# Prompt's attention: values of two key blocks on half the array's columns each, softmax sums on GpSimd

**Trace summary.** The page is one execution under the profiler, slowest core; times in us unless marked ns, Lnnn a source line. Parts: engine busy times, 40 slices in busy tenths (PEclk is TensorE's granted clock), DMA queues, the critical chain, the costliest instruction groups (busy, mean ns, idle before and its releaser), DMA issues. The chain is left out here.

```text
span 3780.1 us, 54535 instructions
## 1 busy us (share of the span) xinstructions
PE 3628.9 (96%) x20888; PEld 3168.6 (84%) x20888; DVE 1616.7 (43%) x3505; ACT 1170.0 (31%) x2318; POOL 336.5 (9%) x416
## 2 busy tenths in 40 slices
PE   8999999899999999998879999999999999999998
PEld 8999999777777677776668889999999999888886
DVE  4000277755544544444544444444444444432222
ACT  5122222333333333332223333333333333321111
POOL 3000000211211111121200000000000000000000
PEclk9999999999999999999979999999999999999999
DMA  4212322312221022015443421111111111432222
GB/s 157 70 62 65 83 70 70 86 31 48 48 60 41 25 58 51 17 57 178 159 153 123 128 70 47 46 46 46 46 46 46 46 46 35 153 126 81 81 81 68
DMA packets 328019, 278.90 MB, mean 74 GB/s; under 512 B 97106, under 2 KB 292802, under 8 KB 326781
## 3 DMA queue, kind: packets, MB, share of 16 engines
q1 hardware_dynamic: 318207, 258.03, 23.0%
q0 software_dynamic: 5216, 18.23, 1.4%
q10 hardware_dynamic: 4416, 0.14, 0.1%
HBM read 190.70 MB, written 85.65 MB: 73 GB/s over the span
## 5 line engine op out<-in xcount | busy, mean ns | idle before, releaser
L2624 PE MATMUL bank<-ffn_hn_hi,ffn_w_parts 128*128 128x436 f32 (+1 forms) x3520 | 986.4, 361 | 2.1 <-ACTq L2731 2.1
L2624 PEld LDWEIGHTS bank<-ffn_hn_hi,ffn_w_parts 128*128 128x128 f32 x3520 | 661.3, 188 | 38.8 <-issue 2.4
L2624 PE MATMUL bank<-ffn_hn_lo,ffn_w_parts 128*128 128x436 f32 (+1 forms) x1760 | 634.1, 360 | 0.0
L416 PE MATMUL bank<-in_xh,in_wh 128*128 128x436 f32 (+1 forms) x1280 | 357.5, 360 | 2.3 <-DVE in_wh L634 2.3
L2624 PEld LDWEIGHTS bank<-ffn_hn_lo,ffn_w_parts 128*128 128x128 f32 x1760 | 330.8, 188 | 19.3
L2658 PE MATMUL bank<-ffn_down_wa,ffn_g_hi 128*128 (+1 forms) x1224 | 329.0, 391 | 4.0 <-DVE ffn_g_lo L2953 3.9
L2760 ACT COPY ffn_raw<-bank 128x436 f32<-128x436 f32 (+1 forms) x220 | 110.3, 501 | 704.3 <-PE bank L2624 649.7
L1552 PE MATMUL bank<-heads_p_pT,heads_p_v 128*65 128x512 f32 (+3 forms) x640 | 286.4, 529 | 10.3 <-issue 9.8
L2887 DVE TENSOR_SCALAR ffn_hist<-ffn_raw 128x2 f32 (+2 forms) x264 | 45.1, 171 | 547.3 <-ACT ffn_acc L2764 544.5
L2658 PEld LDWEIGHTS bank<-ffn_down_wa,ffn_g_hi 128*128 128x128 f32 x1224 | 229.8, 188 | 53.5 <-DVE ffn_down_wa L2950 3.3
L1609 ACT ACTIVATE heads_p_pT<-bank 128x512 f32<-128x512 f32 (+1 forms) x320 | 170.1, 533 | 271.6 <-PE bank L1537 170.1
(11 more groups left out here) (419 smaller groups left out, 6231.2 us busy)
## 6 DMA issues: line engine op xcount, KB each, us to landing
ffn_w<-in_w_up_dram SPq DMA_DIRECT2D x44, 512.0 KB, 5.0
ffn_g_raw<-scratch_g SPq DMA_DIRECT2D x110, 192.0 KB, 2.3
scratch_g<-ffn_acc SPq DMA_DIRECT2D x88, 218.0 KB, 2.0
heads_s_k<-in_cache_fox_k_dram SPq DMA_DIRECT2D x8, 2048.0 KB, 13.6
heads_s_v<-in_cache_fox_v_dram SPq DMA_DIRECT2D x8, 2048.0 KB, 8.3
heads_d_qkvT<-scratch_gch SPq DMA_DIRECT2D x17, 768.0 KB, 5.6
ffn_y<-in_w_down_dram SPq DMA_DIRECT2D x22, 512.0 KB, 3.4
scratch_gch<-in_work SPq DMA_DIRECT2D x48, 218.0 KB, 1.9
```

The lines of the kernel that those rows point to most:

```text
L416: mm = pe.matmul(bank[:, 4 + i % 2, 0:wide], a[:, k, :], b[:, k, col:col + wide], start=(k == 0 and m == 0), stop=(k == KD - 1 and m == 2))
L2624: mm = pe.matmul(bank[:, pair(n) + e, 0:width], w_parts[a][:, part, e, k, :], x[:, k, cols], start=(k == 0 and m == 0), stop=(k == KD - 1 ...
```

**Timings so far.**

| | before |
|---|---|
| median of 3 | 3784.72 us (3778.65 to 3788.28) |
| profiled execution, its span | 3781.76 us, 3780.1 us |
| TensorE busy | 3628.9 us, 96% |
| VectorE, ScalarE, GpSimd busy | 43%, 31%, 9% |
| value products of the prompt, first and last start | 764.9 and 1712.1 us |
| TensorE busy in 1000 to 1250 us, 1250 to 1500 us | 237.39, 234.88 us; granted clock 1.00 |
| TensorE busy in 1850 to 1900, 1900 to 1950, 1950 to 1985 us | 44.31, 48.10, 15.77 us; granted clock 0.97, 0.73, 0.71 |
| GpSimd busy in 764 to 1714 us, sum of its four stretches | 150.53 us |

**Reference program.**

```python
def fox_block(qi, cq, qpos, k, v, ck):
    logits = jnp.einsum('bqhd,bkhd->bhqk', qi, k) * FOX_DIM ** -0.5
    logits = logits + cq[..., :, None] - ck[..., None, :]
    logits = jnp.where(mask, logits, -jnp.inf)        # key position <= query position
    p = jax.nn.softmax(logits, axis=-1)
    return jnp.einsum('bhqk,bkhd->bqhd', p, v)
...
proj = rmsnorm(x, norm_mix_w) @ w_in                  # q, k, v, forget values; q, k, v and gates of the delta rule
mix = concat([o_fox, o_gdn]); h = x + mix @ w_o       # then the gated convolutional feed-forward layer
```

**Change tried.** Value products are issued once for two key blocks: the even block on the output partitions 0 to 63, the odd one on 64 to 127. The column of ones is gone; GpSimd adds the exponentials of a group's blocks into `acc`, and `turn_out` gets the sums by a product with a column of ones. In place of the transposes `turn_out` multiplies by `fold` (two stacked identities), which turns and adds the two halves. `pT` has four buffers, and an exponential waits for the products and for the adds that read its buffer. `acc` and `oT` lie in space lent from the delta rule's `S_s`, whose load waits for the prompt's end. Planned times: the key columns cost 1.81e-3 instead of 2.65e-3 and `SPEED` is 0.58, GpSimd's delta-rule work is given planned times and is woven with the adds, and the sample's last output is planned 10.2 us later. `top_parts` has one buffer instead of two.

```diff
@@ -881,6 +881,7 @@
                 self.load_gates(sp, t + 1)
                 load_z(t + 1)
             if t == NC - 2:
+                sp.wait_ge(self.prompt.s["row_free"], len(self.prompt.uses))
                 sp.dma_start(self.S_s[:].rearrange("p b h n -> p (b h) n"),
                              io["state_gdn"][0].rearrange("b h k n -> k (b h) n")).then_inc(s["state_loaded"], 16)
         yield self.last_at(NC) + 40.0
...
@@ -1146,8 +1147,11 @@
         nc.gpsimd.memset(self.half[:], -0.5).then_inc(s["gnorm_ready"], 1)
         pool.wait_ge(s["gnorm_ready"], 1)
         for t in range(self.NC + 1):
+            late = self.start(t) + self.ROOTS
+            yield self.start(t) + 5.0
             pool.wait_ge(s["sumsq_ready"], t + 1)
             inverse_root(self.unit, self.ss, EPS, 2 * GH, "unit_ready", t)
+            yield late + 9.0
             pool.wait_ge(s["scaled_ready"], 5 * t + 2)
             pool.wait_ge(s["fac_v"], 4 * t + 3)
             nc.gpsimd.tensor_tensor(self.kbG[:], self.kn[:], self.per_head(self.f_bG[:]), ALU.mult) \
...
+            yield late + 14.3
             pool.wait_ge(s["lt_ready"], 2 * t + 1)
...
                 output(t - 1)
+            yield late + 22.0
             weigh_z(t)
+        yield self.last_at(self.NC) + 28.0
         output(self.NC)
 
     def vector(self, dve):
...
-    SPEED = 0.62
+    SPEED = 0.58
+    NPT = 4
...
-        self.v = ph.sb("p_v", [P, 2, NB, FD + 1])
+        self.v = ph.sb("p_v", [P, 2, NB, FD])
...
-        self.top_parts = ph.sb("p_top_parts", [P, 2, 4, self.KM], F32R)
-        self.pT = ph.sb("p_pT", [P, 3, BANK])
-        self.oT, self.inv, self.o = ph.sb("p_oT", [FD + 1, BANK]), ph.sb("p_inv", [P, 2, 4]), ph.sb("p_o", [P, 2, 4, FD])
+        self.top_parts = ph.sb("p_top_parts", [P, 4, self.KM], F32R)
+        self.pT, self.fold = ph.sb("p_pT", [P, self.NPT, BANK]), ph.sb("p_fold", [P, FD])
+        self.inv, self.o = ph.sb("p_inv", [P, 2, 4]), ph.sb("p_o", [P, 2, 4, FD])
+        flat = lent[:].rearrange("p b h n -> p (b h n)")
+        end = flat.shape[1]
+        self.acc = flat[:, end - 3 * BANK:end - BANK].rearrange("p (a n) -> p a n", a=2)
+        self.oT = flat[:, end - BANK:]
...
-            return 2.65e-3 * sum(self.width(G, b) for b in range(self.blocks(G))) + 0.95e-3 * first + 1.6 + \
+            return 1.81e-3 * sum(self.width(G, b) for b in range(self.blocks(G))) + 0.95e-3 * first + 1.6 + \
...
+        self.summed = [self.first_key[G] - G + max(b, 1) for G, b in self.key_at]
...
-                    sp.wait_ge(s["pv_mm"], self.first_key[G])
+                    sp.wait_ge(s["pv_mm"], self.first_key[G] // 2)
...
         def turn_out(r, G):
+            out, g = self.row_bank(r), G % self.NG
+            if G == 0:
+                pe.wait_ge(s["f_step"], NB + 1)
             pe.wait_ge(s["oT_ready"], G + 1)
             for i in range(4):
-                mm = pe.transpose(self.row_bank(r)[:, i * (FD + 1):(i + 1) * (FD + 1)], self.oT[:, i * P:(i + 1) * P],
-                                  c["ident"][0:FD + 1, 0:FD + 1])
+                rows = slice(0, FD if g == 0 and i == 0 else P)
+                pe.matmul(out[:, i * FD:(i + 1) * FD], self.oT[rows, i * P:(i + 1) * P], self.fold[rows, :],
+                          start=True, stop=True)
+            pe.wait_ge(s["p_summed"], self.summed[self.first_key[G] + self.blocks(G) - 1])
+            for i in range(4):
+                mm = pe.matmul(out[:, 4 * FD + i:4 * FD + i + 1], self.acc[:, G % 2, i * P:(i + 1) * P], c["ones"][:, 0:1],
+                               start=True, stop=True)
             mm.then_inc(s["row_mm"], 1)
...
@@ -1543,14 +1564,19 @@
         s = self.s
         for (G, b), at in self.key_at.items():
             h, g = divmod(G, self.NG)
-            u, wide, last = self.first_key[G] + b, self.width(G, b), self.blocks(G) - 1
+            if b % 2 == 0:
+                continue
+            u, last, FD = self.first_key[G] + b, self.blocks(G) - 1, self.FD
             yield at + 4.0
-            if b == 0:
+            if b == 1:
                 pe.wait_ge(s[f"v_loaded{h % 2}"], 16 * (h // 2) + 16)
                 after(pe, s["oT_ready"], G)
             pe.wait_ge(s["p_ready"], u + 1)
-            pe.matmul(self.bank[0:self.FD + 1, self.out, BANK - wide:BANK], self.v[:, h % 2, b, :],
-                      self.pT[:, u % 3, BANK - wide:BANK], start=(b == 0), stop=(b == last)).then_inc(s["pv_mm"], 1)
+            for e in range(2):
+                cols = slice(BANK - self.width(G, b - 1 + e), BANK)
+                mm = pe.matmul(self.bank[e * FD:(e + 1) * FD, self.out, cols], self.v[:, h % 2, b - 1 + e, :],
+                               self.pT[:, (u - 1 + e) % self.NPT, cols], start=(b == 1), stop=(b == last))
+            mm.then_inc(s["pv_mm"], 1)
...
-            after(act, s["pv_mm"], u - 2)
-            nc.scalar.activation(self.pT[:, u % 3, BANK - wide:BANK], self.bank[:, self.keys[u % 2], BANK - wide:BANK],
+            if u >= self.NPT:
+                act.wait_ge(s["pv_mm"], (u - self.NPT) // 2 + 1)
+                act.wait_ge(s["p_summed"], self.summed[u - self.NPT])
+            nc.scalar.activation(self.pT[:, u % self.NPT, BANK - wide:BANK], self.bank[:, self.keys[u % 2], BANK - wide:BANK],
                                  ACT.Exp).then_inc(s["p_ready"], 1)
...
-            act.wait_ge(s["pv_mm"], self.first_key[G] + self.blocks(G))
+            act.wait_ge(s["pv_mm"], (self.first_key[G] + self.blocks(G)) // 2)
             if G >= 1:
                 act.wait_ge(s["row_mm"], self.use["o", G - 1] + 1)
-            nc.scalar.copy(self.oT[:], self.bank[0:self.FD + 1, self.out, :]).then_inc(s["oT_ready"], 1)
+            nc.scalar.copy(self.oT, self.bank[:, self.out, :]).then_inc(s["oT_ready"], 1)
...
@@ -1626,6 +1654,27 @@
             dve.wait_ge(s["f_step"], n)
             nc.vector.tensor_tensor(self.before[:, n, :], self.before[:, n - 1, :], self.f[:, n - 1, :], ALU.add) \
                 .then_inc(s["f_step"], 1)
+
+    def sums_gpsimd(self, pool):
+
+        s, nc = self.s, self.nc
+        for (G, b), at in self.key_at.items():
+            u, wide, acc = self.first_key[G] + b, self.width(G, b), self.acc[:, G % 2, :]
+            cols, p = slice(BANK - wide, BANK), self.pT[:, u % self.NPT, :]
+            if b == 0:
+                continue
+            yield at + 3.4
+            pool.wait_ge(s["p_ready"], u + 1)
+            if b == 1:
+                if G >= 2:
+                    pool.wait_ge(s["row_mm"], self.use["o", G - 2] + 1)
+                before = self.pT[:, (u - 1) % self.NPT, :]
+                if wide < BANK:
+                    nc.gpsimd.tensor_copy(acc[:, 0:BANK - wide], before[:, 0:BANK - wide])
+                nc.gpsimd.tensor_tensor(acc[:, cols], before[:, cols], p[:, cols], ALU.add).then_inc(s["p_summed"], 1)
+            else:
+                pool.wait_ge(s["p_summed"], self.summed[u] - 1)
+                nc.gpsimd.tensor_tensor(acc[:, cols], acc[:, cols], p[:, cols], ALU.add).then_inc(s["p_summed"], 1)
 
...
-                top, hi, lo = self.top[:, G % 2, :], self.top_parts[:, G % 2, :, 96], self.top_parts[:, G % 2, :, 97]
+                top, hi, lo = self.top[:, G % 2, :], self.top_parts[:, :, 96], self.top_parts[:, :, 97]
                 nc.vector.tensor_reduce(top, self.low[:, G % 2, :, 0:g + 1], AX.X, ALU.max).then_inc(s["top_step"], 1)
                 if G == 0:
-                    dve.wait_ge(s["edges_ready"], 2)
+                    dve.wait_ge(s["edges_ready"], 1)
+                else:
+                    dve.wait_ge(s["row_mm"], self.use["m", G - 1] + 1)
                 dve.wait_ge(s["top_step"], 2 * G + 1)
                 nc.vector.tensor_copy(hi, top).then_inc(s["top_step"], 1)
...
+            if G == 0:
+                for sem in self.prj.chan_stored:
+                    dve.wait_ge(sem, 16 * (self.prj.chunks // 2))
+                nc.vector.tensor_reduce(self.fold[:], self.c["ident"][:].rearrange("p (e d) -> p d e", d=FD), AX.X, ALU.add) \
+                    .then_inc(s["f_step"], 1)
             dve.wait_ge(s["m_ready"], G + 1)
...
         def normalise(r, G):
             a = G % 2
-            turned = self.row_bank(r)[:, 0:4 * (FD + 1)].rearrange("p (n d) -> p n d", d=FD + 1)
+            turned = self.row_bank(r)[:, 0:4 * FD].rearrange("p (n d) -> p n d", d=FD)
             dve.wait_ge(s["row_mm"], r + 1)
-            nc.vector.reciprocal(self.inv[:, a, :], turned[:, :, FD]).then_inc(s["inv_ready"], 1)
+            nc.vector.reciprocal(self.inv[:, a, :], self.row_bank(r)[:, 4 * FD:4 * FD + 4]).then_inc(s["inv_ready"], 1)
             dve.wait_ge(s["inv_ready"], G + 1)
             if G >= 2:
                 dve.wait_ge(s[f"o_stored{a}"], 16 * (G // 2))
-            tt(self.o[:, a], turned[:, :, 0:FD], spread(self.inv[:, a, :].unsqueeze(2), [P, 4, FD]), ALU.mult) \
```

(42 more changed lines are left out.)

**Estimate beforehand.** TensorE was taken to set the pace: about 109 us saved by pairing, less 23 to 38 us for turning the output, left about 80 us, of which about 40 would survive the order. Predicted 3742 us, range 3700 to 3768.

**Effect.** The kernel now needs 1.1% more time.

The change makes the kernel slower: 3824.62 us (median of 4, 3818.57 to 3831.28) against 3784.61 us, ratio 1.0111 (95% interval 1.0097 to 1.0125), or 40 us. The forecast was 3742 us, 42 us faster.

A forecast was written before the change was run, and what follows sets the result against it.

The forecast's parts named there:

- two 64-column products in the time of one, which saves about 109 us: Prompt attention's value products on TensorE: column groups run at the same time, saving about 109 of about 230 us.
- The size of the new output step: Turning the output: twelve more TensorE passes per group, 60 to 100 ns each, 23 to 38 us for 32 groups.
- no bottleneck on average: GpSimd in the attention stage: 288 adds, some 320 us of 820, beside 150 us of its own work.
- The feared loss of 0.4 us a block: Exponentials wait for GpSimd's late adds: 128 us over 320 blocks, ending at 3830 us; slower overall given 0.04.
- The order: Sample's attention ends before the delta rule's last chunk, which runs alone at reduced clock; about 40 of 80 us survive.
- That saved TensorE work is saved time: Attention stage, 764 to 1714 us: TensorE, busy 95 to 96%, sets the pace; it loses about 80 us net.

The follow-up runs named there:

- the pairs alone: Kernel after with planned end back at 975 us (SPEED 0.4957), old four-transpose turn_out, no GpSimd adds or waits for them: 3743.06 us, ratio 0.9894.

**Why the prediction was wrong.**

**The main cause.** With the pairs alone, in the old plan, the kernel took 3743.06 us, 40 us less than before; the new output step and the adds brought it to 3801.55 us, 58 us more; the tighter plan to 3824.62 us, another 23. The change loses because its pairing pays 40 us where the forecast had 109 on TensorE, and most of what is missing is the switch of the array to 64-column products and back: 0.35 us for each of 160 pairs, 55 us by the steps between the records' ends. An unpaired kernel whose only edit was 64 in place of 65 columns showed that price by itself, 99 us for 320 products, or 0.31 us each.

**The step that failed** was "two 64-column products in the time of one, which saves about 109 us". The first half is nearly right: four passes take 1.08 us, two took 1.02. The second treated the products as if what stands before and behind them did not care. The trace of before held the warning. The eight passes of the sample's attention begin at 1945.76 us, and their follower only 0.99 us later, while the follower of a 65-column product begins 0.46 us after it:

```profile
1946.75 0.49 PE L1841 MATMUL bank<-heads_s_sums,heads_s_pick 128*128 128x512 f32 x1
```

The Trainium skill, "TensorEngine Tiling (Array Packing)", section Key Properties, says that "Changing tiling mode (not just tile) drains the TensorE". The trace agrees as far as it can show this: with 64-column weights 0.15 us are added on the way in and 0.20 us on the way out.

**The size of the new output step** (twelve more passes a group, 60 to 100 ns each, 23 to 38 us) was too low. All sixteen passes take about 112 ns, and not only the twelve that were added; the four transposes before had 62 ns. That makes 1.5 us a group, an estimate of 49 us for 32 groups. With the old transposes put back, in the tight plan, the kernel took 3784.92 us, 40 us less. The clock also fell more often with the new step (below). The Trainium skill, same page, section Instruction Overhead, says that "A matmul with free_dim=1 has same latency as free_dim=60"; the trace agrees, with 107 ns a pass for one column and 105 for 64, from start to start.

**GpSimd** ("no bottleneck on average") had no term in the sum. Without its adds the kernel took 3814.5 us, about 10 us less: a small miss. The feared loss of 0.4 us a block, 128 us, did not come. (The forecast ended this case at 3830 us; 128 us on top of its own 3742 would be 3870.) In the old plan the output step and the adds together cost 58 us; how these divide was not measured there, only in the tight plan (40 and 10).

**The order** was the right mechanism: the last chunk of the delta rule started at 1924 and not 1854 us, ran alone, and had a granted clock of 0.73. It was priced at 40 us; putting the planned end back gave 23, and a tight plan in the kernel before, without pairs or adds, cost 34. Most of this is the clock and not waiting. In the profiled executions of either comparison TensorE issues the same instructions, has 58 us more at 1.2 GHz, is busy for 27 and 23 us longer, and idle for only 8 and 13 us longer.

**That saved TensorE work is saved time** in a stage where TensorE is busy 95% was too simple as well. With the value products of every odd block cut to 8 columns and nothing added, the value products took 97 us less, and 56 arrived. Of the rest, 17 us came back in the instructions right behind the cut products, 16 us became idle time, and 13 more us were spent at 1.2 GHz, which cost at most 7 (an estimate: half of them). The pairs alone lost less in this way: 109 less 55 us of switching is 54, and 40 arrived; there TensorE's idle time rose by 5 us, and the time at 1.2 GHz again by 13.

The ledger: the pairs -40 (109 saved, 55 for switching, 14 left over), output step and adds +58, tight plan +23; sum +41, measured 40. Its steps are differences between runs that follow each other, so the sum has to come out; the 14 is only what remains. The forecast had -109, +30 and +40 for the three. The pairs brought 69 us less than that, the output step and the adds cost 28 more, and the plan cost 17 less.

**What to carry to other kernels.**

Before you divide the array for small products, look at what stands before and behind them: each move into 64-column products and back costs 0.35 us here, so a pair of 512-column f32 products (0.85 us saved) keeps 60% of its gain, and a pair of 256 columns (0.43 us) a fifth. The second pass of a product paid nothing, so it should help to put as many divided products in a row as the buffers allow; rows longer than a pair were not tried. A pass that streams 1 column costs as much as one of 64, 0.11 us with 128x128 weights: count the passes of a step that only turns or sums. When work leaves a woven program, check in the trace that the last part of the other streams does not end up alone: here a plan tighter than the real pace cost 23 to 34 us, most of it through time at the lower clock.

**What the runs showed of the hardware.**

- One column decides: with weights of 65 columns neither the 0.15 nor the 0.20 us is there, with 64 both are, and the kernel is 99 us slower. The price does not depend on the columns streamed (seen from 128 to 512) and is not paid again by the second pass (429 ns with 64 and with 65).
- Behind a pass of only 8 columns the next instruction takes about 0.10 us longer (330 against 232 ns for one of 512 columns).
- TensorE's clock fell with the engine almost fully busy. In the attention stage 51 of 864 us were at 1.2 GHz after the change, in eleven falls; nine of them come right behind a turn_out, sixteen passes of 64 and of 1 column, with 0.3 to 0.8 us idle beside them. The kernel before had none in 904 us, the pairs alone 3 us in 859, the pairs with turn_out and adds in the old plan 24 in 918, three of its six falls behind a turn_out. The kernel before with its odd value products cut had 17 in 853. With the old turn_out and the tight plan it was still 31 us in eight falls, seven of them behind 1.5 to 2.9 us of idle and one behind 0.8. One fall behind a turn_out in the timeline of the kernel after; the delta rule's eight passes take 1.88 us, where eight at the full clock take 1.05 to 1.16 us in the same trace, and the next pair takes 1.97 us in place of 1.08:

```profile
1337.78 1.10 PE L1519 MATMUL bank<-heads_p_fold,heads_d_S_s 128*128 128x64 f32 x8 [0.46 <-DVE heads_p_low L1694]
1338.72 1.00 PE L1523 MATMUL bank<-ones,heads_d_S_s 128*128 128x1 f32 x8
1339.59 1.88 PE L934 MATMUL bank<-heads_d_kb,heads_d_XT 128*128 128x128 f32 x8
...
1343.09 1.97 PE L1577 MATMUL bank<-heads_p_pT,heads_p_v 128*64 128x512 f32 x4
```

- A GpSimd add can hold up a tiny VectorE instruction. The same 128x4 operation (minimum, median, maximum ns), with the pairs alone:

```profile
L1211 DVE TENSOR_SCALAR heads_d_f_q<-heads_d_unit x17: 152/169/171, 731.8 to 1820.6; 128x4 f32<-128x4 f32 x17
```

  and with the new output step and the adds, in the same plan:

```profile
L1211 DVE TENSOR_SCALAR heads_d_f_q<-heads_d_unit x17: 151/748/1233, 729.4 to 1880.5; 128x4 f32<-128x4 f32 x17
```

  Its median goes from 169 to 748 ns, and VectorE's busy time in the attention stage from 460 to 488 us. In each of the eleven longest of these the instruction ends about 26 ns behind the end of a GpSimd add that had begun before it. The output step has no part in it: in the tight plan, with the new output step in both, the longest takes 1249 ns with the adds and 172 without them.
